# Reordering the projections of a gated convolution and pooling block

## The edit

The convolution's value and gate slabs come first in the projection, the pooling slabs after them, then the merge gates. The modulation slabs are placed by two lists: three behind each of the first four slabs, then none or one behind each, and the last eight between the slabs of `w_out`. The merge weights are split in two streams, one for the pooled input and one for the convolution's; the two are laid out as separate arrays on the host. The pooling matmuls and the split of their result move into the merge gates (ahead of the tenth of them). The merge's pooled half is multiplied ahead of and between the two sums of the layernorm, and gated in place in the buffer of the gates. The sum of the two gated halves moves from GpSimd to VectorE. Taps are also run beside the pooling slabs, and the last sum of the modulation moves behind `w_out`. The hunks left out declare semaphores (`p_hi`, `p_lo`, `c_hi`, `c_lo` in place of `b_hi`, `b_lo`) and lay out the weights on the host. Buffers opened in a stack that is closed again share their place with what is opened behind it.

```diff
@@ -49,11 +49,15 @@
 UP_PER_HEAD = 5
 KEPT_BACK = 68
 BIAS_AT = 80
+POOL_AT = 9
 BLOCKS_PER_GROUP = 2
 GROUPS_PER_TILE = SLAB // BLOCKS_PER_GROUP
 ACT_SLOTS = 4
 ROWS = 6
 UNITS_AHEAD = 4
+IN_ORDER = list(range(4, 12)) + list(range(4)) + list(range(12, 28))
+ADA_AFTER_IN = [3] * 4 + [0] * 4 + [1] * 4 + [0] * 4 + [1] * 8 + [0] * 4
+ADA_AFTER_OUT = [2, 2, 1, 1, 1, 1, 0, 0]
 QK_PAIRS = [(c, 4 + c) for c in range(4)] + [(8 + c, 12 + c) for c in range(4)]
 COPY_LAG = 4
 HOT_SLOTS = 3
...
@@ -161,16 +165,20 @@
     ada_acc = sb("ada_acc", [P, 2, D], stack=mix)
     gates = sb("gates", [P, 2 * KT, S], stack=mix)
     conv = sb("conv", [P, CT, S], stack=mix)
-    mixed = sb("mixed", [P, CT, S], stack=mix)
     pool_w = sb("pool_w", [P, CT, P], stack=mix)
+    pooling = ExitStack()
+    mixed = sb("mixed", [P, CT, S], stack=pooling)
+    pooling.close()
+    p_hi = sb("p_hi", [P, CT, S], F32R, stack=mix)
+    p_lo = sb("p_lo", [P, CT, S], F32R, stack=mix)
     front = ExitStack()
     p_pad = sb("p_pad", [P, CT, PAD_POOL + S], stack=front)
     a_val = sb("a_val", [P, S], stack=front)
     glu = sb("glu", [P, CT, PAD_CONV + S], stack=front)
     pooled = sb("pooled", [P, 2, PAD_POOL + S], stack=front)
     front.close()
-    b_hi = sb("b_hi", [P, KT, S], F32R, stack=mix)
-    b_lo = sb("b_lo", [P, KT, S], F32R, stack=mix)
+    c_hi = sb("c_hi", [P, CT, S], F32R, stack=mix)
+    c_lo = sb("c_lo", [P, CT, S], F32R, stack=mix)
     mix.close()
 
     peer = ExitStack()
...
@@ -252,15 +260,14 @@
 
     plan("ada_w", range(16))
     ada_rest = list(range(16, 48))
-    for n in range(28):
+    for i, n in enumerate(IN_ORDER):
         plan("w_in", [n], "in")
-        if n % 4:
-            plan("ada_w", [ada_rest.pop(0)])
+        plan("ada_w", [ada_rest.pop(0) for _ in range(ADA_AFTER_IN[i])])
+    plan("w_pool_up", range(4), "merge_p")
+    plan("w_conv_out", range(4), "merge_c")
     for n in range(8):
-        plan("w_merge", [n], "merge")
-        plan("ada_w", [ada_rest.pop(0)])
-    plan("ada_w", ada_rest)
-    plan("w_out", range(8), "out")
+        plan("w_out", [n], "out")
+        plan("ada_w", [ada_rest.pop(0) for _ in range(ADA_AFTER_OUT[n])])
     plan("w_query", [0, 1], "query")
     for h in range(HEADS):
         if h + 1 < HEADS:
...
@@ -295,7 +302,7 @@
             n_ada += 1
             raw_free[i] = (sm["ada_step"], n_ada)
 
-    by_turns = [slab_of[key, n] for key, n in (("in", 0), ("in", 2), ("query", 0), ("gate_up0", 0), ("out2", 0), ("gate_up1", 0))]
+    by_turns = [slab_of[key, n] for key, n in (("in", 4), ("in", 6), ("query", 0), ("gate_up0", 0), ("out2", 0), ("gate_up1", 0))]
     blocks_of = [2 * DT if stream[i][1] == "down" else SLAB for i in raw_of]
     end_of = [sum(blocks_of[:k + 1 + (k in by_turns)]) - (k in by_turns) for k in range(n_slabs)]
 
...
@@ -376,43 +383,51 @@
         ada_sum(1)
 
 
-        for c in (0, 2):
-            project_both(slab_of["in", c], claim(turn, "p", c, sm["p_out"], c + 1), claim(turn, "p", c + 1, sm["p_out"], c + 2),
-                         h_hi, h_lo, h_ready(0))
         for c in range(CT):
-            project(slab_of["in", 4 + 2 * c], claim(turn, "a", c, sm["a_out"], c + 1), h_hi, h_lo, range(KT), h_ready(0))
-            project(slab_of["in", 5 + 2 * c], claim(turn, "sig", c, sm["sig_out"], c + 1), h_hi, h_lo, range(KT), h_ready(0))
+            pair = claim(turn, "a", c, sm["a_out"], c + 1), claim(turn, "sig", c, sm["sig_out"], c + 1)
+            k = slab_of["in", 4 + 2 * c]
+            if c < 2:
+                project_both(k, *pair, h_hi, h_lo, h_ready(0))
+            else:
+                project(k, pair[0], h_hi, h_lo, range(KT), h_ready(0))
+                project(k + 1, pair[1], h_hi, h_lo, range(KT), h_ready(0))
+        for c in range(CT):
+            project(slab_of["in", c], claim(turn, "p", c, sm["p_out"], c + 1), h_hi, h_lo, range(KT), h_ready(0))
         for n in range(2 * KT):
             if n == 2:
                 ada_sum(2)
-            if n == 13:
+            if n == 7:
                 ada_sum(3)
+            if n == POOL_AT:
+                pe.wait_ge(sm["pool_w_in"], 16)
+                for c in range(CT):
+                    bank = claim(turn, "pool", c, sm["pool_scaled"], c + 1)
+                    pe.wait_ge(sm["mixed"], c + 1)
+                    te.matmul(bank[:], pool_w[:, c, :], mixed[:, c, :], start=True, stop=True).then_inc(sm["pool_mm"], 1)
             project(slab_of["in", 12 + n], claim(turn, "gate", n, sm["gates"], n + 1), h_hi, h_lo, range(KT), h_ready(0))
 
+        def merge(kind, n, a_hi, a_lo, ready):
+            project(slab_of[kind, n // 2], claim(turn, kind, n, sm[kind], n + 1), a_hi, a_lo, range(CT), ready, n % 2 * CT)
+
+        for n in range(6):
+            merge("merge_p", n, p_hi, p_lo, lambda kt: (sm["p_lo"], kt + 1))
         bank = claim(turn, "conv_sum", 0, sm["centered"], CT)
         for c in range(CT):
             pe.wait_ge(sm[f"tap{c}"], CONV_K)
             a = te.matmul(bank[:], ones[:], conv[:, c, :], start=c == 0, stop=c == CT - 1)
         a.then_inc(sm["conv_sum"], 1)
-        pe.wait_ge(sm["pool_w_in"], 16)
-        for c in range(CT):
-            bank = claim(turn, "pool", c, sm["pool_scaled"], c + 1)
-            pe.wait_ge(sm["mixed"], c + 1)
-            te.matmul(bank[:], pool_w[:, c, :], mixed[:, c, :], start=True, stop=True).then_inc(sm["pool_mm"], 1)
+        for n in (6, 7):
+            merge("merge_p", n, p_hi, p_lo, lambda kt: (sm["p_lo"], kt + 1))
         bank = claim(turn, "conv_sq", 0, sm["conv_root"], 1)
         for c in range(CT):
             pe.wait_ge(sm["conv_sq"], c + 1)
             te.matmul(bank[:], ones[:], sq[:, c % 2, :], start=c == 0, stop=c == CT - 1).then_inc(sm["conv_sqsum"], 1)
-
+        ada_sum(4)
         for n in range(KT):
-            if n == 6:
-                ada_sum(4)
-            k = slab_of["merge", n]
-            project(k, claim(turn, "merge_p", n, sm["merge_p"], n + 1), b_hi, b_lo, range(CT), lambda kt: (sm["b_lo"], kt + 1))
-            project(k, claim(turn, "merge_c", n, sm["merge_c"], n + 1), b_hi, b_lo, range(CT, KT), lambda kt: (sm["b_lo"], kt + 1), CT)
-        ada_sum(5)
+            merge("merge_c", n, c_hi, c_lo, lambda kt: (sm["c_lo"], kt + 1))
         for n in range(KT):
             project(slab_of["out", n], claim(turn, "out", n, sm["x_mix"], n + 1), h_hi, h_lo, range(KT), lambda kt: (sm["m_lo"], kt + 1))
+        ada_sum(5)
         norm_ones(1)
 
 
...
@@ -718,11 +733,6 @@
 
 
         for c in range(CT):
-            ahead(slab_of["in", c])
-            ac.wait_ge(*done_slab("in", c))
-            se.activation(p_pad[:, c, PAD_POOL:], banks_of["p", c][:], ACT.Identity, bias=col("b_in", c)).then_inc(sm["p_out"], 1)
-
-        for c in range(CT):
             ahead(slab_of["in", 4 + 2 * c])
             if c:
                 ac.wait_ge(sm["glu"], c)
...
@@ -731,11 +741,21 @@
             ahead(slab_of["in", 5 + 2 * c])
             ac.wait_ge(*done_slab("in", 5 + 2 * c))
             se.activation(tmp[:, c % 2, :], banks_of["sig", c][:], ACT.Sigmoid, bias=col("b_in", 2 * CT + c)).then_inc(sm["sig_out"], 1)
+        for c in range(CT):
+            ahead(slab_of["in", c])
+            ac.wait_ge(*done_slab("in", c))
+            se.activation(p_pad[:, c, PAD_POOL:], banks_of["p", c][:], ACT.Identity, bias=col("b_in", c)).then_inc(sm["p_out"], 1)
         for n in range(2 * KT):
             ahead(slab_of["in", 12 + n])
+            if n == POOL_AT:
+                for c in range(CT):
+                    ac.wait_ge(sm["pool_scaled"], c + 1)
+                    se.copy(p_hi[:, c, :], tmp[:, c, :]).then_inc(sm["p_hi"], 1)
             ac.wait_ge(*done_slab("in", 12 + n))
             se.activation(gates[:, n, :], banks_of["gate", n][:], ACT.Sigmoid, bias=col("b_in", 3 * CT + n)).then_inc(sm["gates"], 1)
 
+        for m in range(4):
+            ahead(slab_of["merge_p", m])
         for c in range(CT):
             ac.wait_ge(sm["centered"], c + 1)
             if c == 0:
...
@@ -743,21 +763,18 @@
             if c >= 2:
                 ac.wait_ge(sm["conv_sqsum"], c - 1)
             se.activation(sq[:, c % 2, :], conv[:, c, :], ACT.Square).then_inc(sm["conv_sq"], 1)
-        for c in range(CT):
-            ac.wait_ge(sm["pool_scaled"], c + 1)
-            se.copy(b_hi[:, c, :], tmp[:, c, :]).then_inc(sm["b_hi"], 1)
         ac.wait_ge(sm["conv_sqsum"], CT)
         se.activation(rstd[:], banks_of["conv_sq", 0][:], ACT.Sqrt, scale=1.0 / CW, bias=eps[:]).then_inc(sm["conv_root"], 1)
         for c in range(CT):
             ac.wait_ge(sm["ln_y"], c + 1)
-            ac.wait_ge(sm["b_lo"], c + 1)
+            ac.wait_ge(sm["p_lo"], c + 1)
             se.activation(tmp[:, c, :], conv[:, c, :], ACT.Sigmoid, bias=col("conv_ln_b", c)).then_inc(sm["ln_sig"], 1)
         for c in range(CT):
             ac.wait_ge(sm["ln_out"], c + 1)
-            se.copy(b_hi[:, CT + c, :], tmp[:, c, :]).then_inc(sm["b_hi"], 1)
```

(84 more changed lines are left out.)

## The computation

```python
mod = silu(c) @ ada_w + ada_b                      # six parts of 1024: shift1, scale1, gate1, shift2, scale2, gate2
h = rmsnorm(x, norm1_g) * (1.0 + scale1) + shift1
proj = h @ w_in + b_in                             # 1024 -> 3584
p = proj[..., :512]
a = proj[..., 512:1536]
g = proj[..., 1536:]
y_pool = pool_branch(p, pool_w, pool_scale, pool_up)   # (window means - p) by groups @ pool_w, * scale, @ pool_up
y_conv = conformer_branch(a, dw_kernel, dw_bias, ln_g, ln_b, conv_out)
        # glu = a[:512] * sigmoid(a[512:]); depthwise causal conv of 31 taps; layernorm; silu; @ conv_out
merged = sigmoid(g[..., :1024]) * y_pool + sigmoid(g[..., 1024:]) * y_conv
x = x + gate1 * (merged @ w_out)
h2 = rmsnorm(x, norm2_g) * (1.0 + scale2) + shift2     # goes into the expert layer, then the second block
```

## Where the time went without the edit

| what | value |
|---|---|
| median of 3 runs | 2857.61 us (2855.99 to 2860.29) |
| the profiled execution: own time, and span of its profile | 2858.12 us, 2856.3 us |
| TensorE matmul busy | 2574.4 us (90%) |
| VectorE (DVE) busy | 1875.1 us (66%) |
| ScalarE (ACT) busy | 978.7 us (34%) |
| GpSimd (POOL) busy | 612.3 us (21%) |
| chain that ended last, by engine | PE 77%, DVE 11%, ACT 3% |
| 120 to 200 us: VectorE busy | 80.00 us of 80 |
| 210 to 260 us: TensorE busy | 28.77 us of 50 |

### One profiled run, no edit

How to read it: one execution, slowest core, us unless ns; L and a number is a source line. 1 busy time by engine, 2 the same in 40 slices (tenths; PEclk the granted TensorE clock), 3 DMA queues, 4 the chain that set the end, 5 groups by cost and what they waited for, 6 DMA issues and landing times.

```text
span 2856.3 us, 31768 instructions
## 1 busy us (share of the span) xinstructions
PE 2574.4 (90%) x12199; PEld 2163.9 (76%) x12199; DVE 1875.1 (66%) x3383; ACT 978.7 (34%) x1324; POOL 612.3 (21%) x418
## 2 busy tenths in 40 slices
PE   3997899999999999999942999799997987999997
PEld 2884689999998999998732777688885643788886
DVE  6797489979967888888722887544323647454433
ACT  2222233337753333333311334323223534333321
POOL 2400245550003444445310331100000001100000
PEclk9998999999999999999975999999998998999999
DMA  6542334456668999999966994232313210232221
GB/s 237 167 155 91 125 97 141 141 167 227 223 230 312 342 345 339 340 342 325 347 180 125 332 340 172 74 103 92 100 52 131 93 52 19 74 103 96 96 96 52
DMA packets 190262, 505.33 MB, mean 177 GB/s; under 512 B 16352, under 2 KB 83680, under 8 KB 188448
## 3 DMA queue, kind: packets, MB, share of 16 engines
q1 hardware_dynamic: 127296, 304.85, 31.4%
q0 software_dynamic: 38144, 138.43, 13.6%
q10 hardware_dynamic: 24672, 60.03, 6.9%
HBM read 457.37 MB, written 45.88 MB: 176 GB/s over the span
## 4 chain that ended last, share of the span: by engine, by line
PE 77%; DVE 11%; ACT 3%; ACTq 3%; issue 2%; DMA 2%; POOL 1%; another core or an unknown queue 1%; SPq 0%; DVEq 0%; POOLq 0%
PE bank L333 24%; PE bank L335 23%; PE bank L334 23%; PE bank L484 3%; DVE conv L1138 2%; DVE w_lo L1064 2%; ACTq L860 2%; ACT w_hi L671 1%; PE bank L590 1%; PE bank L614 1%; DVE ada_acc L1052 1%; POOL sq_sum L1566 1%; DVE y_tok L1356 1%; ACTq L888 1%
## 5 line engine op out<-in xcount | busy, mean ns | idle before, releaser
L333 PE MATMUL bank<-h_hi,w_hi 128*128 128x512 f32 (+1 forms) x2336 | 877.9, 376 | 41.1 <-DVE h_lo L1106 14.8
L334 PE MATMUL bank<-h_lo,w_hi 128*128 128x512 f32 (+1 forms) x2336 | 860.4, 368 | 0.0
L335 PE MATMUL bank<-h_hi,w_lo 128*128 128x512 f32 (+1 forms) x2336 | 860.2, 368 | 0.0
L1064 DVE TENSOR_TENSOR w_lo<-raw,w_hi 128x1024 fp32r<-128x1024 f32 x423 | 524.7, 1243 | 505.2 <-ACT w_hi L671 503.3
L671 ACT CAST w_hi<-raw 128x1024 fp32r<-128x1024 f32 x480 | 502.2, 1048 | 663.5 <-PE bank L335 562.9
L333 PEld LDWEIGHTS bank<-h_hi,w_hi 128*128 128x128 f32 x2336 | 443.6, 190 | 103.4 <-issue 27.5
L334 PEld LDWEIGHTS bank<-h_lo,w_hi 128*128 128x128 f32 x2336 | 443.4, 190 | 54.9 <-issue 2.0
L335 PEld LDWEIGHTS bank<-h_hi,w_lo 128*128 128x128 f32 x2336 | 442.6, 189 | 53.4
L333 PE MATMUL bank<-w_hi,act_hi 128*128 128x512 f32 x768 | 307.8, 401 | 112.5 <-DVE act_lo L1334 110.9
L335 PE MATMUL bank<-w_hi,act_lo 128*128 128x512 f32 x768 | 304.8, 397 | 0.0
L334 PE MATMUL bank<-w_lo,act_hi 128*128 128x512 f32 x768 | 304.8, 397 | 0.0
(11 more groups left out here) (221 smaller groups left out, 2773.0 us busy)
## 6 DMA issues: line engine op xcount, KB each, us to landing
raw<-expert_u_dram SPq DMA_DIRECT2D x128, 512.0 KB, 4.7
raw<-expert_v_dram SPq DMA_DIRECT2D x128, 512.0 KB, 8.3
raw<-ffn_gate_up_dram SPq DMA_DIRECT2D x88, 512.0 KB, 3.3
raw<-w_in_dram SPq DMA_DIRECT2D x52, 512.0 KB, 4.3
raw<-ada_w_dram SPq DMA_DIRECT2D x48, 512.0 KB, 4.2
g_scratch<-stage ACTq DMA_DIRECT2D x12, 2048.0 KB, 7.2
g_tile<-g_scratch SPq DMA_DIRECT2D x32, 768.0 KB, 10.0
raw<-ffn_down_dram SPq DMA_DIRECT2D x44, 512.0 KB, 3.3
```

Source lines behind the costliest of these rows:

```text
L333: te.matmul(out, a_hi, b_hi, start=start, stop=False)
L334: te.matmul(out, a_hi, b_lo, start=False, stop=False)
L335: te.matmul(out, a_lo, b_hi, start=False, stop=stop).then_inc(sm["blocks"], 1)
L1064: ve.tensor_tensor(w_lo[:, k % SPLIT_SLOTS, :], raw[:, i % RAW_SLOTS, :], w_hi[:, k % SPLIT_SLOTS, :].bitcast(F32), ALU.subtract).then_inc ...
```

## Expected

TensorE bounds until the merge gates are done, then tap-laden VectorE, then the norm. 27 us gained behind the gates, less 9.5 (later start) and 3.4 (pooling matmuls), gives about 14: 2844 us, 8 in 10 between 2835 and 2853.

## Measured

About level: a run takes 0.50% more time than it did.

The changed kernel takes 2873.38 us (median of 6 runs, 2868.79 to 2876.14); the kernel before took 2858.94 us on the same chip. The ratio is 1.0050, with a 95% interval of 1.0037 to 1.0063: slower by 14 us, where 14 us less was forecast.

What follows compares the result with a forecast made beforehand.

Steps and rivals of the forecast that it cites:

- Earlier taps relieve VectorE at no price: Convolution taps in the first block: moved about four slabs, some 21 us, forward, they should be over before the merge gates.
- The forecast's rival: Up to the gates' end: twelve early modulation slabs starve loads, delay taps; about 2866 us; slower had chance 0.04.
- the rival's other half: VectorE stays the limit to the end of the gates, and its added work in the merge costs the rest.
- the term for the pooling matmuls: Pooling matmuls, now standing among the merge gates, give back about 3.4 us.
- The first matmul comes 8.5 to 10 us later: Projection start: seven more modulation steps on VectorE and shared loads delay it from 55.09 by 8.5 to 10 us, unhidden.
- Behind the gates 27 us are gained: From last gate to last `w_out` tile: 109.5 us in all, 27 less than the 136.5 before.
- the 5 us for VectorE's hold-ups in merge and `w_out`: Behind the gates: VectorE, with addition and modulation steps too, holds up tiles of merge and `w_out` by about 5 us.
- Nothing behind the first block changes: The kernel after the first block: no change in time expected there.

## Review

### Why the prediction was wrong

The main cause of the slowdown is that the new order put GpSimd's window sums under VectorE's convolution taps, and the two engines slow each other. VectorE, which sets the pace there, lost 13.9 us from 119 to 155 us: six taps took up to 8.87 us where they take 4.05 alone. TensorE then waited for the low halves of the weights, which VectorE makes. In the kernel before, with nothing changed but that GpSimd started the same sums under the taps, the time rose by 15.3 us; in the changed kernel, with the sums left out, 10.8 us came back for 10.7 us less stretching; with the old order of the slabs and everything else of the change kept, 17.1 us came back. The second cause is a bank wait behind the second norm, worth 8.6 us.

Point by point, by the first block's marks:

- **Earlier taps relieve VectorE at no price.** The forecast moved the taps some 21 us forward, took them to cost the same wherever they stand, and let the stretch up to the last gate grow by the 3.4 us of the pooling matmuls alone. This is the step that failed. The taps did start earlier, at 92.55 us instead of 106.90, which is the forecast's 21 us less most of the late start; yet they ended at 234.1 us instead of 230.4. They were over before the gates, as forecast, but only because the gates were late too. The forecast's rival named starved loads as what could delay the taps; it was no load, for VectorE was busy in 34.00 of the 34 us from 121 to 155, but the other engine. That VectorE stays the limit, the rival's other half, was right up to TensorE's last wait for it at 221.4 us. The stretch from the first matmul to the last gate grew by 22.6 us (from 161.1 to 183.7). With the old order of slabs this stretch is 164.3 us, so the term for the pooling matmuls was right (3.2 us), and the order of the slabs accounts for the other 19.4. Leaving the sums out brings it to 171.5 us. So 12.2 us of the 19.4 are GpSimd's window sums, some 3 more go with the four subtractions that were left, and about 4 us are the order's own. The rows place these 4 us, though no run isolates them: with the sums left out TensorE still waited 3.1 us at 211.78 for a low half, with a granted clock of 0.50 behind it, and with the old order it has no such wait. In the new order 102 of the 124 taps stand ahead of VectorE's work on the pooled half, in the old order 78. In TensorE's own terms, 12.9 of the 22.6 us are longer waits for low halves (15.1 where it was 2.2) and 3.2 the pooling matmuls; the 6.5 us left fit the two stretches of 6.7 us at half the clock, which by an estimate cost at most 6.7 us.
- **The first matmul comes 8.5 to 10 us later.** It came 7.5 us later, for the reason given: seven more modulation steps ahead of it. With six of them moved behind, the first matmul came at 55.01 us and the last gate 7.8 us earlier.
- **Behind the gates 27 us are gained.** 22.8 us were, 113.7 us where 109.5 were forecast. Up to the first product of the convolution's half (284.27 us) it took 38.0 us, 1.3 less than forecast, and the norm's chain from root to product took 10.3 us in both kernels. The term that was too small is the 5 us for VectorE's hold-ups in merge and `w_out`: from 284.27 it took 75.8 us to the last tile, where 12 slabs at 5.44 us need 65.3, so 10.5 us. Of these, 4.7 are waits for the tiles' low halves at the start of `w_out`; by an estimate some 4 us more lie in two stretches at the lower clock (0.50 from 284 to 288 us, 0.52 from 316 to 320), in which about 20 matmuls came every 0.43 us and not every 0.23.
- **Nothing behind the first block changes.** This step failed too, at the seam. The last modulation sum moved behind `w_out` and so took, of the eight PSUM banks that go in turn, the one with which the query slabs begin; the addition that frees it stood behind the whole second norm on VectorE, at 378.71 us. TensorE's first query slab waited until 378.92, though its first input tile was ready at 369.96. With the addition ahead of the norm the query slabs followed the last tile by 10.2 us instead of 18.9, and the time fell by 8.6 us.

The sum to the first query matmul: 7.5 (start) + 22.6 (to the last gate) - 22.8 (behind the gates) + 8.7 (the bank) = 16.0 us, beside 14.4 measured between the medians. With both faults taken out (old order of slabs, addition early) the rest of the change gave 10.8 us, ratio 0.9960, and the first query matmul came 12.0 us earlier than before. By the marks this comes from behind the gates, where the pooled half is multiplied around the norm; no run isolates that edit.

The stretching could have been read in the profile of the kernel before. There GpSimd's sums ran from 68 to 103 us, beside only a few operations of VectorE, and those were stretched as well. VectorE's timeline of the kernel before:

```profile
83.30 2.08 DVE L1052 SCALAR_TENSOR_TENSOR ada_acc<-raw,c_act,ada_acc 128x1024 f32<-128x1024 f32 x1
85.30 2.07 DVE L1064 TENSOR_TENSOR w_lo<-raw,w_hi 128x1024 fp32r<-128x1024 f32 x1
...
90.03 2.31 DVE L1052 SCALAR_TENSOR_TENSOR ada_acc<-raw,c_act,ada_acc 128x1024 f32<-128x1024 f32 x1
...
204.69 4.07 DVE L1138 SCALAR_TENSOR_TENSOR conv<-glu,cols,conv 128x512 f32<-128x512 f32 x6
208.66 1.22 DVE L1064 TENSOR_TENSOR w_lo<-raw,w_hi 128x1024 fp32r<-128x1024 f32 x1
209.80 1.28 DVE L1052 SCALAR_TENSOR_TENSOR ada_acc<-raw,c_act,ada_acc 128x1024 f32<-128x1024 f32 x1
```

The same two operations take up to 2.07 and 2.31 us beside GpSimd (others of that stretch 1.25 and 1.63) and 1.22 and 1.28 us without it. At 85 us VectorE had slack and it cost next to nothing: with the sums held back until 115 us, the first matmul came at 54.89 us instead of 55.09, and the first tap at 106.51 instead of 106.90. The Trainium skill, page "SBUF — State Buffer", section "Who interferes with whom", has this as a rule: a VectorE instruction with two inputs in the state buffer contends with a GpSimd instruction that reads it. A tap, a split and a modulation step all have two such inputs, and the trace agrees with the page, with the numbers above. The section calls the shared ports an exclusive lock and says, of VectorE's two-port modes, that whoever issues first has them for the whole instruction while the other blocks fully. Single taps fit a lock better than a slower sharing. With one subtraction of GpSimd (1.43 us, from 123.20) beside six taps, one tap took 1.53 us and all the others 0.74, also the one that was still running when GpSimd began. No run was made to tell the two apart.

### What to carry to other kernels

Before moving work so that two engines overlap, look up in the profile how long each one's operations take where they already overlap, and price the move by those durations; an average over the kernel hides it. A list of waits hides it too, for here the loss stood in longer operations of VectorE and not in idle time before them. Work of an engine off the path, where it slows another, is free only beside an engine with slack, so it matters under what it is moved. When a rotating buffer's last reader is moved on one engine's program, follow the ring to its next claimer: an operation of 0.16 us behind a long loop can hold another engine for the whole loop.

### What the runs showed of the hardware

- A window sum of GpSimd (128x527 from `p_pad`) took 1.06 us while VectorE was idle, and 1.51 us under the taps; the first one under the taps took 3.51 us. So single operations of both engines lose. VectorE lost 13.9 us; GpSimd's pooling work took 34.3 us from first to last before and 35.0 after, and before too VectorE worked beside it part of the time.
- A tap took 0.74 us alone. Under GpSimd's work, in all three kernels that had it there, it took 0.74, 1.09, 1.52 to 1.56 or 1.76 to 1.80 us, with nothing between these.
- A single GpSimd subtraction (128x512, 1.33 to 1.76 us in the trace, the first one 3.49) cost VectorE 0.79 us, each of the four times.
- From 121 to 155 us, where TensorE waited for late weights, its granted clock was 0.90 on average: 1.00 but for a stretch at 0.50, from 138.7 to 145.4 us, around a wait of 4.44 us. In the same 34 us it was 1.00 with the window sums left out, and 1.00 in the kernel before.
- In the first slab after the wait of 16.8 us at the start, matmuls came every 0.43 us up to 66.6 us and every 0.23 us from 67.0 us on. The granted clock reads 1.00 there, so it does not show the cause; but 0.43 us is also the pace from 284 to 288 us, where it reads 0.50.
